# A later place for the norm sums, the block sums and the residual fetch in a two-layer encoder trunk

**Profile.** The page is one execution under the profiler, slowest core; times in us unless marked ns, Lnnn a source line. Parts: engine busy times, 40 slices in busy tenths (PEclk is TensorE's granted clock), DMA queues, the critical chain, the costliest instruction groups (busy, mean ns, idle before and its releaser), DMA issues.

```text
span 2514.9 us, 32967 instructions
## 1 busy us (share of the span) xinstructions
PE 2438.0 (97%) x12882; PEld 2079.7 (83%) x12882; DVE 1373.1 (55%) x1561; ACT 997.8 (40%) x1737; POOL 1256.5 (50%) x814
## 2 busy tenths in 40 slices
PE   7999999899999999998999999998999999999999
PEld 7989997787788888787899899977877888887887
DVE  3476657738555555337244765576385546543442
ACT  4345558613444443202024456585144444431110
POOL 3232114224877777566633321142248877866664
PEclk9999999999999999999999999998999999999999
DMA  4534443221222222643332334442212212226444
GB/s 158 134 117 126 133 157 128 94 94 67 84 84 84 84 82 76 241 143 117 126 134 74 119 126 138 147 139 88 84 67 101 84 67 101 76 94 224 142 142 142
DMA packets 102964, 290.68 MB, mean 116 GB/s; under 512 B 7800, under 2 KB 30328, under 8 KB 101112
## 3 DMA queue, kind: packets, MB, share of 16 engines
q1 hardware_dynamic: 80360, 255.73, 30.0%
q10 hardware_dynamic: 22456, 32.90, 4.0%
HBM read 229.84 MB, written 58.75 MB: 115 GB/s over the span
## 4 chain that ended last, share of the span: by engine, by line
PE 83%; DVE 7%; ACT 4%; issue 2%; DMA 2%; POOL 1%; ACTq 0%; SPq 0%; DVEq 0%; POOLq 0%
PE PS L689 21%; PE PS L693 20%; PE PS L692 20%; PE PS L774 3%; PE PS L778 3%; PE PS L777 3%; PE PS L944 2%; DMA RAW<-wst 2%; PE PS L933 2%; DVE ACC L1735 1%; PE PS L1080 1%; PE PS L1115 1%; PE PS L923 1%; ACT LG L1487 1%; PE PS L922 1%
## 5 line engine op out<-in xcount | busy, mean ns | idle before, releaser
L604 POOL CAST WH<-RAW 128x1024 fp32r<-128x1024 f32 x156 | 179.2, 1149 | 933.3 <-PE PS L689 343.1
L689 PE MATMUL PS<-HH,WH 128*128 128x512 f32 x1264 | 499.2, 395 | 7.3 <-DVE UU L2249 7.0
L693 PE MATMUL PS<-HH,WL 128*128 128x512 f32 x1264 | 495.5, 392 | 0.0
L692 PE MATMUL PS<-HL,WH 128*128 128x512 f32 x1104 | 432.7, 392 | 0.0
L606 POOL TENSOR_TENSOR WL<-RAW,WH 128x1024 fp32r<-128x1024 f32 x156 | 395.6, 2536 | 12.5
L689 PEld LDWEIGHTS PS<-HH,WH 128*128 128x128 f32 x1264 | 238.8, 189 | 60.5 <-issue 7.7
L689 PE MATMUL PS<-AR,WH 128*128 128x512 f32 x704 | 277.5, 394 | 7.8 <-POOL WL L606 6.0
L693 PEld LDWEIGHTS PS<-HH,WL 128*128 128x128 f32 x1264 | 238.6, 189 | 52.3
L693 PE MATMUL PS<-AR,WL 128*128 128x512 f32 x704 | 276.8, 393 | 0.0
L692 PE MATMUL PS<-AR,WH 128*128 128x512 f32 x704 | 276.2, 392 | 0.0
L2228 DVE TENSOR_TENSOR AR<-ARL,AR 128x512 fp32r<-128x512 f32 x88 | 134.8, 1575 | 242.6 <-ACT AR L1672 242.6
(11 more groups left out here) (274 smaller groups left out, 4644.0 us busy)
## 6 DMA issues: line engine op xcount, KB each, us to landing
RAW<-wst SPq DMA_DIRECT2D x156, 512.0 KB, 3.4
TOE<-toe_d SPq DMA_DIRECT2D x64, 512.0 KB, 3.8
act_d<-CVV SPq DMA_DIRECT2D x22, 1024.0 KB, 4.0
ARL<-act_d SPq DMA_DIRECT2D x88, 256.0 KB, 3.1
RAW<-wst SPq DMA_DIRECT2D x20, 1024.0 KB, 4.9
RAWB<-wst SPq DMA_DIRECT2D x20, 1024.0 KB, 4.9
XBS<-xbc_d SPq DMA_DIRECT2D x24, 512.0 KB, 4.1
xbc_d<-CV ACTq DMA_DIRECT2D x16, 512.0 KB, 3.6
```

Source lines behind the costliest of these rows:

```text
L604: nc.gpsimd.tensor_copy(hi, raw).then_inc(hi_done, 1)
L689: ins = nc.tensor.matmul(out, wh, xh, start=first, stop=False, skip_group_check=onto)
L692: nc.tensor.matmul(out, wh, xl, start=False, stop=False, skip_group_check=onto)
L693: return nc.tensor.matmul(out, wl, xh, start=False, stop=last, skip_group_check=onto)
```

**Starting point.**

| | before |
|---|---|
| median of 3 runs | 2511.89 us (2510.75 to 2516.29) |
| the profiled execution | 2516.7 us |
| its span, first to last instruction | 2514.9 us |
| mean granted TensorE clock | 0.990 of full speed |
| TensorE busy | 2438.0 us, 97% |
| VectorE, ScalarE, GpSimd busy | 1373.1 us, 997.8 us, 1256.5 us |
| moved by transfers | 290.68 MB, mean 116 GB/s |

**Computes.**

```python
h = rmsnorm(x, mix_norm_gain[l])
proj = h @ w_in[l]                        # keys, queries, values and nine more blocks of 256 columns
y = concat(ssd_mixer(...), gmlp_mixer(...), attn_mixer(...))
x = x + y @ w_out[l]
hid = dwconv_centred(rmsnorm(x, ffn_norm_gain[l]) @ w_up[l], conv_w, conv_b)   # 1024 -> 2 x 2816, three taps
gate, val = split(hid)
x = x + (silu(gate) * val) @ w_down[l]    # 2816 -> 1024
```

**Patch.** SyncE fetches the two residual halves inside the loop of the down pass, at d = 6 and d = 8. The spread of the second half's norm moves one k-step later in `first_unit` (back stays) and two later in `keys_unit` (back one later). In `pair` the second weight half is waited for only where it is first used. In layer 0's second half, pair 0 does seven of its eight output tiles; spread and back of the first half's norm stand in pair 1, after its second and fifth tile, and pair 0's eighth tile is done inside pair 1, before its eleventh tile, which also raises `w_used` for pair 1. ScalarE does high(1) to high(3) before it waits for gating. VectorE does the gating of v = 2 after the three block sums, and low(1) before the last gating.

```diff
--- before.py
+++ after.py
@@ -510,17 +510,18 @@
                 sp.wait_ge(cb_ready, (l + 1) * 4 * NG)
                 for i in range(5, 8):
                     act_load(l, i)
-                sp.wait_ge(sp_done, (l + 1) * SU * PR)
-                sp.dma_start(X[:, :, half(0)], xmid[:, :, half(0)]).then_inc(x_back[0], 16)
                 down_weights(l, DN_U + 2)
                 act_store(l, NG - 1)
-                sp.dma_start(X[:, :, half(1)], xmid[:, :, half(1)]).then_inc(x_back[1], 16)
                 for d in range(4, 2 * NG):
                     th, last = divmod(d - 4, NG)
                     if last == NG - 1:
                         sp.wait_ge(b_full, l * B_FILLS + 4 * OUT_U + KT * (th + 1))
                     else:
                         sp.wait_ge(ar_used, (2 * l + th) * (NG - 1) + last + 1)
+                    if d in (6, 8):
+                        sp.wait_ge(sp_done, (l + 1) * SU * PR)
+                        th = d // 2 - 3
+                        sp.dma_start(X[:, :, half(th)], xmid[:, :, half(th)]).then_inc(x_back[th], 16)
                     if d == NG - 1:
                         sp.wait_ge(act_out, 16 * (l + 1) * NG)
                     for i in range(2):
@@ -753,7 +754,7 @@
                 pe.wait_ge(a_free, n0 + 4)
                 for th in range(2):
                     for k in range(KT):
-                        if th == 0 and k == 4:
+                        if th == 0 and k == 5:
                             norm_spread(n, 1)
                         if th == 0 and k == 6:
                             norm_back(n, 1)
@@ -795,9 +796,9 @@
                 unit_ready(l, 0)
                 for th in range(2):
                     for k in range(KT):
-                        if th == 0 and k == 2:
+                        if th == 0 and k == 4:
                             norm_spread(n, 1)
-                        if th == 0 and k == 5:
+                        if th == 0 and k == 6:
                             norm_back(n, 1)
                         pe.wait_ge(h_ready, (2 * n + th) * KT + k + 1)
                         for t in range(th * 4, th * 4 + 4):
@@ -1214,35 +1215,46 @@
 
                 n0 = b0 + 4 * OUT_U
 
-                def pair(th, d, order, before=()):
+                def pair(th, d, order, begins=0, before=(), done=True):
 
                     u = DN_U + th * NG + d
-                    s, first, d_at = u % SLOTS, d == 0, th * NG + d
-                    unit_ready(l, u)
+                    pe.wait_ge(w_ready, 2 + (l * UNITS + u) * 2 + 1)
                     for j, (kk, dt) in enumerate(order):
                         for at, step in before:
                             if at == j:
                                 step()
-                        i = th * FT + 2 * d + kk
+                        if kk and not order[j - 1][0]:
+                            unit_ready(l, u)
                         if j < 2 or kk != order[j - 1][0]:
-                            pe.wait_ge(act_ready, 1 + l * 2 * FT + i + 1)
-                        if first and kk == 0:
+                            pe.wait_ge(act_ready, 1 + l * 2 * FT + th * FT + 2 * d + kk + 1)
+                        if d == kk == 0:
                             if th == 0:
                                 pe.wait_ge(f_conv, 2 * ((l + 1) * 2 * NG - 2) + (dt // 2 + 1 if dt >= 4 else 2))
                             else:
                                 pe.wait_ge(b_free, 4 + BF + n0 + dt + 1)
-                                if dt == KT - 1 and l + 1 < DEPTH:
-                                    pe.wait_ge(rb_ready, l + 1)
-                        xh, xl = AR[:, RING[i % 8], 0], AR[:, RING[i % 8], 1]
-                        last = mm3(bank(dt), wtile(s, kk * 1024 + dt * P), (xh, xl), first and kk == 0,
-                                   d == NG - 1 and kk == 1, w_used if j == 0 else None)
+                        i = th * FT + 2 * d + kk
+                        last = mm3(bank(dt), wtile(u % SLOTS, kk * 1024 + dt * P),
+                                   (AR[:, RING[i % 8], 0], AR[:, RING[i % 8], 1]), d == kk == 0,
+                                   d == NG - 1 and kk == 1, w_used if j == begins else None)
                         if d == NG - 1 and kk == 1:
                             last.then_inc(b_full, 1)
-                    if d < NG - 1:
+                    if d < NG - 1 and done:
                         last.then_inc(ar_used, 1)
+
+                def delayed():
+
+                    dt = KT - 1
+                    pe.wait_ge(b_free, 4 + BF + n0 + dt + 1)
+                    pe.wait_ge(rb_ready, l + 1)
+                    for kk in range(2):
+                        i = FT + kk
+                        last = mm3(bank(dt), wtile((DN_U + NG) % SLOTS, kk * 1024 + dt * P),
+                                   (AR[:, RING[i % 8], 0], AR[:, RING[i % 8], 1]), kk == 0, False)
+                    last.then_inc(ar_used, 1)
 
                 by_k = [(kk, dt) for kk in range(2) for dt in range(KT)]
                 by_t = [(kk, dt) for dt in range(KT) for kk in range(2)]
+                but_last = [(kk, dt) for kk in range(2) for dt in range(KT - 1)]
                 n = 2 * l + 2
                 for th in range(2):
                     for d in range(NG):
@@ -1250,9 +1262,11 @@
                             pair(th, d, by_t)
                         elif th == d == 0:
                             pair(th, d, [(kk, 4 * q + dt) for q in range(2) for kk in range(2) for dt in range(4)])
-                        elif d == 0 and l + 1 < DEPTH:
-                            pair(th, d, [(kk, dt) for kk in range(2) for dt in range(KT - 1)] + [(0, KT - 1), (1, KT - 1)],
-                                 ((4, lambda: norm_spread(n, 0)), (9, lambda: norm_back(n, 0))))
+                        elif th and d == 0 and l + 1 < DEPTH:
+                            pair(th, d, but_last, done=False)
+                        elif th and d == 1 and l + 1 < DEPTH:
+                            pair(th, d, but_last + [(0, KT - 1), (1, KT - 1)], 10,
+                                 ((2, lambda: norm_spread(n, 0)), (5, lambda: norm_back(n, 0)), (10, delayed)))
                         else:
                             pair(th, d, by_k)
 
@@ -1707,11 +1721,13 @@
                     if v % 2 == 0:
                         silu(g, 0)
                         silu(g, 1)
+                for d in range(1, 4):
+                    high(d)
                 if l + 1 < DEPTH:
                     act.wait_ge(f_gate, 2 * (l + 1) * NG)
                     act.dma_start(PARM[:], params[l + 1]).then_inc(par_in, 16)
                     nc.scalar.preload_act_table(ACT.Sqrt)
-                for d in range(1, NG + 3):
+                for d in range(4, NG + 3):
                     high(d)
                 if l + 1 < DEPTH:
                     mix_norm(2 * l + 2, 4 + BF + (l + 1) * B_FILLS - 16, high)
@@ -2238,7 +2254,7 @@
                 low_combo(3)
                 for v in range(STD, 2 * NG):
                     n, b = l * SU + v - STD, 4 * (v % 2)
-                    if v % 2 == 0:
+                    if v % 2 == 0 and v > STD:
                         gated(v // 2 - 1, 0)
                         gated(v // 2 - 1, 1)
                     dve.wait_ge(sp_done, n * PR + 2)
@@ -2250,6 +2266,9 @@
                     dve.wait_ge(su_done, n * 3 + 2)
                     dve.wait_ge(sp_done, n * PR + 4)
                     TT(bank(b + 3), UU[:], bank(b + 2), ALU.add).then_inc(su_done, 1)
+                    if v == STD:
+                        gated(v // 2 - 1, 0)
+                        gated(v // 2 - 1, 1)
                     dve.wait_ge(sp_done, n * PR + 6)
                     TT(bank(b + 1), QS[:], bank(b + 1), ALU.add).then_inc(cb_ready, 1)
                     if v == 2 * NG - 1:
@@ -2258,9 +2277,10 @@
                     TT(bank(b + 2), QS[:], bank(b + 2), ALU.add).then_inc(cb_ready, 1)
                     conv(v, 0)
                     conv(v, 1)
+                low(1)
                 for ct in range(2):
                     gated(NG - 1, ct)
-                for d in range(1, NG + 3):
+                for d in range(2, NG + 3):
                     low(d)
                 if l + 1 < DEPTH:
                     mix_norm(2 * l + 2, add_down, low)
```

**Predicted.** TensorE, busy for 97% of the span, bounds the kernel; 10.0 + 2.8 + 2.4 + 9.5 + 9.0 = 33.7 us gives 2483.0 from the profiled execution, 2478.2 from the median; with 1.8 us of clock absent, 2480 us, range 2470 to 2498.

**Effect.** Faster: a run takes 1.1% less time than it did.

| | before | changed |
|---|---|---|
| median | 2514.09 us (2510.75 to 2517.29, 4 runs) | 2486.05 us (2485.22 to 2487.31, 4 runs) |
| profiled execution | 2516.7 us | 2485.22 us |
| span, mean granted clock | 2514.9 us, 0.990 | 2483.4 us, 0.996 |

The ratio is 0.9889, 95% interval 0.9872 to 0.9906: 28 us, 1.1% faster, between 24 and 32 us.

The account below looks back on a forecast made before the run.

Parts of the forecast that it names:

- the QS copy's: Wait at product 4 of the next unit after the earlier block sums: 1.0 us given back in each layer, bounds 0 and 3.3.
- the keys copy's: Wait in layer 1's keys unit, second half's fourth tile, for ScalarE's copy freeing bank 0: about 1.4 us given back.
- pair 2's: Wait before pair 2 of layer 0's second half, down pass, for GpSimd's weight split: 0.7 us given back.
- Down pass, sums one pair later: Layer 0's norm spread moved into pair 1: the wait goes with 0.6 us to spare; gain 10.7 - 0.7 = 10.0 us.
- Block sums before gating: Product 5's waits for UU, 6.3 and 5.2 us, go; 2.0 given back one unit later; gain 9.5 us.
- one of the three that I named: Three chains behind the gating (store, taps, GpSimd) that end within a microsecond of each other.
- First up unit: Norm spread one k-step later, back unmoved because the root sets it: 2.0 us in layer 0, 0.4 in layer 1, gain 2.4.
- Start of the down pass: First pairs' waits for weights behind the residual fetch and for a low part behind gating go: gain 9.0 us in both layers.
- The gate chain: Rival, 15%: it eats the early block sums, the QS copy stays where it was, 3.3 us in each layer; 2485.
- the residual fetches: Rival, 10%: in their new place they hold up weights, 3.8 us for each of four fetches, 15 us; 2495.
- the slower case: Rival, 3%: weights behind a moved residual fetch land after more than 22.6 us; at 25 us it costs 43 us, 2521.
- the estimate of 13.6: Lower-clock cost over five stretches by the Trainium skill's rule (throttled time times one half), 13.6 us; not used in the sum.

Follow-up runs that it names:

- f_adds: The changed kernel with VectorE's low(13) moved from before the eight down additions to behind their sums; 2482.75 us.
- u_sums: The changed kernel with layer 0's old pair order and down-pass sums put back (spread and back in pair 0 of the second half); 2494.08 us.
- f_taps: The changed kernel with ScalarE's two taps of v = 2 ahead of its cast 5 for the next unit; 2484.96 us.
- u_norms: The changed kernel with spread and back at their old k-steps in the first up unit and in layer 1's keys unit; 2491.36 us.
- u_lows: The changed kernel with high(1) to high(3) put back behind the wait for all gating and low(1) behind the last gating; 2489.27 us.
- u_halves: The changed kernel with both weight halves waited for at the start of a pair again; 2496.82 us.
- u_fetch: The changed kernel with the two residual fetches put back before the loop of the down pass; 2482.56 us.
- u_both: The changed kernel with the residual fetches put back before the loop and both weight halves waited for at a pair's start; 2501.59 us.
- f_small: The changed kernel with the up norm's mean earlier, the keys copy after two high_norm steps, and pair 1's delayed tile and w_used earlier; 2483.06 us.

**Why the prediction was right, and where its steps failed.**

- **Which waits go, and what replaces them**: all that I named went. Of those forecast as given back, the QS copy's was 1.3 us for 1.0, the keys copy's 1.3 for 1.4, pair 2's 0.55 for 0.7. Three kinds I did not have: the down addition's 1.76, the back step's 0.76 in each layer, though I had worked out that the root sets it, and the low part's 0.33 and 0.47. The sum's own slack held too: L707 has no wait.
- **Down pass, sums one pair later**: 7.9 us for 10.0. The wait went, as in "so the wait goes with 0.6 us to spare"; the step that failed is the list of new costs behind it, in which I had pair 2's weights alone. I followed the last sum and not the seventh addition. In the kernel before, pair 0's seventh and eighth tiles stood behind the 7.5 us wait, and the additions that free their banks were done in its cover; without it the seventh tile waits 1.76 us. f_adds shows the cause, u_sums that it is the long wait's cover.
- **Block sums before gating**: 8.3 for 9.5. The stalls went as forecast (6.3 and 5.2); the term mis-sized is the QS copy: I had 1.0 us given back, and the wait with the restart behind it took 1.6 in each layer. Its releaser is GpSimd's chain (f_taps), one of the three that I named.
- **First up unit**: 1.6 for 2.4. I had 2.0 in layer 0 and 0.4 in layer 1 from the distance of root and back step; what the profile shows is the clock in layer 0 and nothing in layer 1 (u_norms), because a late low part took back the 0.6 to 0.8 us that other executions of the same code keep.
- **Start of the down pass**: 9.2 for 9.0, a right number with half a reason; 2.0 of it are the high and low parts (u_lows), the rest the late weights. "Elsewhere weights are ready long before and the edit is worth nothing", I wrote of the single waits, and gave their place to the residual fetch. The moved fetches would indeed have cleared the start alone (u_halves has no wait there), but so would the single waits (all but 0.3 us, u_fetch), and in the new place these hide up to 2.6 us before pair 7. I had costed that place at nothing by its first half, and that half did land in time, 12.3 us after its issue; the second half was not in the reckoning.
- **The step from the profile to the median**: I took the profiled execution, 2516.7, for 4.8 us too high and let the median of three runs, 2511.89, stand. With nine runs the median of the kernel before is 2515.99. From the profiled execution my sum gave 2483.0, 3.0 us under the measured 2486.05; from the low median it gave 2478.2, and I said 2480. That the medians differ by less than the two profiled executions (28.0 against 31.5) is in part the few runs of before.
- **The rivals**: none came true as a whole. The gate chain took 1.6 of the 3.3 us a layer that it had; the residual fetches cost nothing for certain only with the single waits, without which one fetch cost up to 2.8 us.
- **Slips of arithmetic**, none of which moves the forecast: the stretches' losses add to 40.1 us, not 39.9; less the idle waits, they leave 11.4 us in the five stretches at the lower clock, not 10.4, beside the estimate of 13.6; the slower case is 2480 + 43 = 2523, not 2521.

**What to carry to other kernels.**

When a long wait is removed, list every wait that sat in its shadow in program order behind it, not only the chain that set it: the seventh addition, at 1146.46, was in the same timeline as the last sum. An edit that relaxes when a half is needed and one that brings it earlier hide the same wait; undo them one by one before saying which earned it. And aligning two traces by the n-th record of the busy engine gives a ledger to 0.1 us where medians of a few runs give 3 us, but one execution's ledger holds its chances too: at the first up unit the same code differed by 0.6 to 0.8 us, and each fall of the clock adds its own. Compare several kernels that share a place before giving its step to an edit.

**What the runs showed of the hardware.**

- The same wait can cost two prices. The 1.8 us wait before the seventh tile stands in nine kernels; in five of them (f_taps, u_lows, u_norms, u_halves, u_both) the clock fell to 1.2 GHz for 3.4 us behind it, which cost another 1.6 us, and in the other four it did not. The same program may show either: of the 1.3 us waits before the up norms in the kernel before, one was followed by a fall and one was not. The stretch of f_small with that wait:

```profile
1130.00:1145.00 15.00, 13.25 (x63) 1.00 0.33 106
```

And of f_taps:

```profile
1130.00:1145.00 15.00, 13.24 (x56) 0.89 0.31 98
```

- A sum of two 128x512 tiles in SBUF on VectorE takes 0.68 us when GpSimd is idle (f_adds, 1127.70, above), and 3.75 us for two while it splits weights (1132.79); an addition with one operand in PSUM takes 0.68 us outside a split (f_adds, 1127.10) and inside one (the changed kernel, 1133.35). The three block sums, each with an operand in PSUM, took 0.67, 0.69 and 0.69 us in the changed kernel (635.84 to 637.96) beside GpSimd's differences. Which engine starts first matters too: in the rows under u_norms the low-part subtraction that starts 0.09 us after GpSimd's instruction takes 1.76 us, the one that starts 0.01 us before it takes 0.69, and then GpSimd's takes 1.84 in place of 1.29. The nine kernels that share this place give 18 such pairs in the two layers: in the eight where GpSimd starts 0.04 us or more ahead, the subtraction takes 1.67 to 1.80 us; in the ten others it takes 0.68 or 0.69 and GpSimd's instruction 1.65 to 1.86. GpSimd's timeline in the changed kernel shows the split around 1133.35:

```profile
1132.82 1.50 POOL L605 CAST WH<-RAW 128x1024 fp32r<-128x1024 f32 x1
1134.40 2.74 POOL L607 TENSOR_TENSOR WL<-RAW,WH 128x1024 fp32r<-128x1024 f32 x1
```

The Trainium skill (SBUF — State Buffer, two separate sides) describes a lock on a shared pair of ports, for which an operation with two SBUF inputs and GpSimd contend; these rows agree with it.
